# q, k and v projected from raw x, the norm applied behind the projection, and TensorE kept multiplying in three waits

## The chip, the cores and the metric

One NeuronCore of one Trainium2 chip runs the kernel, in one launch. The metric is the device time in microseconds of that launch; lower is better. "PE" is TensorE, "PEld" its weight load, "DVE" VectorE, "ACT" ScalarE, "POOL" GpSimd, "SP" SyncE, which here only issues DMAs.

## The reference, cut to what matters

One layer of a decoder block on 256 tokens of width 1024, all float32:

```
h  = x * rsqrt(mean(x*x) + eps) * norm1_g
[u | q | k | v | g_pool | g_attn] = h @ w_in          # q, k, v: 8 heads of 64
q  = rmsnorm over each head of 64 (q) * q_norm_g ;  k likewise ;  v as it is
mix = sigmoid(g_pool) * (pool_mixer(u) @ w_pool_up)
    + sigmoid(g_attn) * (stick_breaking_attention(q, k, v) @ w_attn_up)
x  = x + mix @ w_out
x  = x + MoE(rmsnorm(x, norm2_g))    # top 4 of 32 experts, each 1024 -> 2048 -> 1024
```

The per-token factor `rsqrt(mean(x*x)+eps)`, called rstd below, is one number for a whole row of h. A row of q can therefore be projected from `x * norm1_g` and scaled afterwards; and in the head norm of q and k the factor cancels except in the place of eps: with the raw projection, eps becomes eps * (mean(x*x) + eps).

## The kernel before

The kernel is one hand-ordered program. Each engine has its own list of instructions, run strictly in order, and they meet by semaphores (`wait_ge`, `then_inc`). T = 2 tiles of P = 128 tokens, KD = 8 chunks of 128 of the width (index k), S = 256 tokens.

**Precise products.** A weight block of 512 columns (`raw`, 2 MB, loaded in two halves of 1 MB with rows of 1 KB) is split in two: ACT copies it to `w_hi` in a rounded format (`split` of ACT, L545), DVE subtracts to get the rest, `w_lo` (`split` of DVE, through `tt` at L704, both inputs in SBUF). The activations are split too (`act_in[:,0]` by ACT at L556, `act_in[:,1]` by DVE at L740). PE then multiplies high by high, high by low, low by high (`mm3`, through `mm` at L1104). Blocks come in the order q, k, v, u, gp0, gp1, pool_up, ga0, ga1, attn_up, out0, out1; five `raw` buffers and two `w_hi` buffers go round, and SP loads a block when `used(b - 5, h)` says that the buffer is free.

**The start.** SP issues x in two tiles, three small gain loads (L322), block q, the pool weights, and then further blocks. ACT squares x with row sums (L534), DVE makes the mean (`mean`, L707), POOL raises it to -0.5 (`power`, L464), DVE multiplies x by rstd into `xn` (L722), PE transposes `xn` into banks 0 to 3 (L1113), ACT and DVE split the transposed tile times the gain. Then PE projects q, k, v (`project`), each half a block at a time. POOL's list is: identity, wait for the mean, `power`, then some 20 instructions that build constants (L472 to L488), a clearing of `kz` (L491), then two `power` calls for the head norms of q and k.

**Head norms.** For q and then k: ACT squares the bank (L565), DVE sums heads (L752) and forms the mean, POOL `power`, DVE multiplies (`qn`, `kn`, L704, one input in PSUM). PE transposes `qn` ahead of block v and `kn` between the halves of block v (L1173). DVE writes `qT` (L765), splits half of block u, and writes `kz` (L775); PE starts the first attention scores when `s_qk` reaches 6, that is, when `kz` is whole. Between these, DVE also makes `w_lo` of the blocks v and u.

**The rest.** PE then works through 20 units (`UNITS`), the output projection, the router, and a gather of the tokens by expert. The expert loop follows. SP loads gate and up weights in slots of 2 MB and down weights in slots of 1 MB. The first gate loads wait for `used(7, 1)` to `used(11, 1)`, since they take the place of the weight blocks; the last of those is the end of the output projection.

Of the kernel before, what the change touches and what calls it, by code (L numbers as in the profile page):

```python
# [5 lines left out]
P = 128  # L6
# [18 lines left out]
def hybrid_block_kernel(nc, x, norm1_g, w_in, q_norm_g, k_norm_g, w_pool_grp, pool_scale, w_pool_up,  # L25
# [28 lines left out]
    with ExitStack() as ctx:  # L54
# [61 lines left out]
        mix_in = nc.alloc_sbuf_tensor_at("mix_in", [P, 2, 2, PAIRS, S], F32R, offset=ring_at + PR_AT * BW * 4)  # L116
        act_in = nc.alloc_sbuf_tensor_at("act_in", [P, 2, KD, S], F32R, offset=scratch_at)
# [5 lines left out]
        out_sb = gate_ring[:, 4:8, FH:2 * FH]  # L123
        act_f = act_in[:].rearrange("p a k n -> p a (k n)").bitcast(F32)
        hT = carve(scratch, 0, KD, S)
        kz = carve(scratch, 4096, HEADS, S)
        xn = carve(scratch, 4096, T, D)
# [3 lines left out]
        spos = carve(scratch, 6912, 2, 384)  # L131
        stage_down = carve(scratch, 6144, D)[0:E]
# [65 lines left out]
        s_small, s_rw = sem("small_loaded"), sem("gains_loaded")  # L198
        s_bias = sem("biases_loaded")
# [10 lines left out]
        s_xn, s_xT, s_hTh, s_hT = sem("xn_ready"), sem("x_transposed"), sem("hT_hi"), sem("hT_ready")  # L210
# [49 lines left out]
        def used(b, h):  # L260

            if BLOCKS[b] in ("q", "k", "v"):
                return (s_first, b + 1) if h == 0 else (s_proj, 2 * b + 2)
            if BLOCKS[b] in ("out0", "out1"):
                return (s_first, b - 6) if h == 0 else (s_wo, 2 * b - 18)
# [11 lines left out]

        def pieces(b):

            n = 4 if b == 0 else 2  # L280
            before = 0 if b == 0 else 4 + 2 * (b - 1)
            return [(i * BW // n, BW // n, before + i + 1) for i in range(n)]
# [18 lines left out]
        def _(sp):  # L301
# [18 lines left out]
            for r, src in ((ROW_G1, norm1_g), (ROW_G2, norm2_g), (ROW_PS, pool_scale)):  # L320
                n = src.shape[1] // P
                sp.dma_start(rows[r:r + n, :], src[0].rearrange("(k p) -> k p", p=P)).then_inc(s_rw, 16)  # L322
            load_block(0)
# [119 lines left out]
        def _(pool):  # L443
# [49 lines left out]
            for n in range(2):  # L493
# [32 lines left out]
        def _(act):  # L526
            for r, src in ((ROW_Q, q_norm_g), (ROW_K, k_norm_g)):
                for half in range(2):
                    act.dma_start(rows[r:r + 1, half * HD:(half + 1) * HD], src).then_inc(s_rw, 16)


            for t in range(T):
                act.wait_ge(s_x[t], 16)
                last = nc.scalar.activation(hT.rearrange("p a b -> p (a b)")[:, t * D:(t + 1) * D], x_sb[:, t],  # L534
                                            ACT.Square, accum_out=tiny[:, t:t + 1])
            last.then_inc(s_sumsq, 1)

            def split(b, which=slice(0, None)):

                for lo, n, _ in pieces(b)[which]:  # L540
# [3 lines left out]
                    act.wait_ge(s_load[b % NRAW][h], 16 * (b // NRAW) + 16)  # L544
# [4 lines left out]
            split(0, slice(0, 2))  # L549
            act.wait_ge(s_cols, 1)  # L550
            act.wait_ge(s_xT, 1)
            act.wait_ge(s_mean, 1)
            for k in range(KD):
                if k == KD // 2:
                    split(0, slice(2, 3))
                nc.scalar.activation(act_in[:, 0, k, :], bank[k // 2][:, (k % 2) * S:(k % 2 + 1) * S], ACT.Copy,  # L556
                                     scale=cols[:, ROW_G1 + k:ROW_G1 + k + 1]).then_inc(s_hTh, 1)
            split(0, slice(3, 4))
            split(1)
            for n in range(2):  # L560
                for t in range(T):
# [3 lines left out]
                    nc.scalar.activation(squares[:, t], bank[PROJ[n] + t][:], ACT.Square).then_inc(s_sumsq, 1)  # L565
                split(2 + n)
            for t in range(T):
                act.wait_ge(s_proj, 5 + t)
                nc.scalar.activation(vn[:, t], bank[PROJ[2] + t][:], ACT.Copy).then_inc(s_vn, 1)

            for n, (name, j) in enumerate(UNITS):
# [31 lines left out]
                if name == "mix":  # L603
                    act.wait_ge(s_unit, n + 1)
                    for g in (2 * j, 2 * j + 1):
# [89 lines left out]
        def _(dve):  # L695
# [22 lines left out]
            dve.wait_ge(s_sumsq, 1)  # L718
            mean(0, (tiny[:, 2:4], tiny[:, 0:2]), D)
            dve.wait_ge(s_rstd, 1)  # L720
            for t in range(T):
                nc.vector.tensor_scalar(xn[:, t], x_sb[:, t], tiny[:, 4 + t:5 + t], None, ALU.mult) \  # L722
                    .then_inc(s_xn, 1)
            dve.wait_ge(s_rows, 1)
            nc.vector.tensor_copy(cols[:, 0:NROWS], bank[4][:, 0:NROWS]).then_inc(s_cols, 1)
# [9 lines left out]
            split(0, slice(0, 2))  # L735
            for k in range(KD):
                if k == KD // 2:
                    split(0, slice(2, 3))
                dve.wait_ge(s_hTh, k // 2 * 2 + 2)
# [842 lines left out]
```

## Time and profile before

| | us |
|---|---|
| median of three runs | 1103.54 (1101.73 to 1104.43) |
| the profiled execution's own time | 1101.13 |
| its span, first to last instruction | 1099.4 |
| PE busy | 1006.6 (92%) |
| DVE busy | 271.5 (25%) |
| ACT busy | 170.3 (15%) |
| POOL busy | 19.3 (2%) |
| bytes moved by DMA | 431.09 MB, mean 392 GB/s |

The shares are averages over two very different parts: some 180 us of projections, attention and router, and some 920 us of experts. What a change in the first part is worth has to be read there.

### The profile page before, as it was taken

Reading aid. Unit: us, or ns where it says so; the run is one execution under the profiler, and the core shown is the slowest. Engines: PE = TensorE matmul, PEld = TensorE weight load, DVE = VectorE, ACT = ScalarE, POOL = GpSimd, SP = SyncE. Lnnn points to the kernel's source line nnn. Section 1 sums busy time; section 2 is a strip of 40 time slices with the busy share of each in tenths; the row PEclk is TensorE's granted clock in tenths of the full one; section 3 lists DMA queues with packets and bytes.
Section 4 is the critical chain, followed back from the end, with each engine's and each line's share of the span. In section 5 each row is a group of like instructions: output and inputs, shape, how many; then the busy total and the mean of one; then the engine's idle time right before and its main releaser. Section 6 shows DMA issues by size and latency. Waiting matters only on the chain.

```text
span 1099.4 us, 14001 instructions
## 1 busy us (share of the span) xinstructions
PE 1006.6 (92%) x5709; PEld 481.7 (44%) x5709; DVE 271.5 (25%) x475; ACT 170.3 (15%) x244; POOL 19.3 (2%) x37
## 2 busy tenths in 40 slices
PE   6999998999999999999998898888888888888997
PEld 6989997333333333333333333333333233333332
DVE  5656786211111111111111111111111101111111
ACT  5477434110000000000000000000000000000001
POOL 3200001000000000000000000000000000000000
PEclk9999998999999999999999999999999999999999
DMA  9944669999999999999999999999999999999997
GB/s 316 330 128 133 233 238 374 429 423 424 425 429 426 427 426 422 426 425 427 427 427 428 427 424 427 427 425 426 427 426 426 424 426 427 426 429 426 426 425 296
DMA packets 63048, 431.09 MB, mean 392 GB/s; under 512 B 6364, under 2 KB 27376, under 8 KB 30224
## 3 DMA queue, kind: packets, MB, share of 16 engines
q1 hardware_dynamic: 63016, 430.75, 95.1%
q8 instruction: 17, 0.28, 0.1%
q14 instruction: 7, 0.06, 0.0%
q10 hardware_dynamic: 8, 0.00, 0.0%
HBM read 429.69 MB, written 1.05 MB: 392 GB/s over the span
## 4 chain that ended last, share of the span: by engine, by line
PE 49%; DMA 40%; DVE 5%; SPq 3%; issue 2%; ACT 1%; DVEq 0%
PE bank L1104 47%; DMA gate_ring<-in_w_gate_up_dram 36%; DMA down_ring<-in_w_down_dram 4%; SPq L350 2%; DVE area_x L1032 1%; PE bank L1430 1%; DVE area_x L704 1%; DVE area_x L1016 1%; DVE area_x L1017 1%; DMA raw<-in_w_in_dram 1%; SPq L414 0%; DVE area_m L704 0%; SPq L424 0%; DVE w_lo L704 0%; DVE area_x L1020 0%
## 5 line engine op out<-in xcount | busy, mean ns | idle before, releaser
L1104 PE MATMUL bank<-gate_ring,area_m 128*64 128x512 f32 x2048 | 458.9, 596 | 44.6 <-DMA gate_ring<-in_w_gate_up_dram 44.4
L1104 PEld LDWEIGHTS bank<-gate_ring,area_m 128*64 128x64 f32 x2048 | 145.3, 137 | 335.4 <-issue 258.9
L1104 PE MATMUL bank<-down_ring,area_x 128*64 128x512 f32 x1008 | 225.2, 596 | 17.4 <-DVE area_x L1032 12.2
L1016 DVE TENSOR_SCALAR area_x<-bank 128x512 f32<-128x512 f32 x28 | 19.4, 691 | 640.7 <-PE bank L1104 640.7
L1104 PEld LDWEIGHTS bank<-down_ring,area_x 128*64 128x64 f32 x1008 | 70.0, 137 | 153.7 <-issue 130.7
L1104 PE MATMUL bank<-area_m 128*128 128x128 bf16 (+5 forms) x976 | 116.2, 281 | 1.8 <-DVE area_m L704 1.1
L1104 PEld LDWEIGHTS bank<-area_m 128*128 128x128 bf16 (+4 forms) x976 | 73.5, 115 | 54.3 <-issue 49.9
L644 ACT ACTIVATE area_x<-area_x 128x512 f32<-128x512 f32 x28 | 17.6, 630 | 435.5 <-DVE area_x L1016 435.5
L652 ACT ACTIVATE area_m<-bank 64x512 f32<-64x512 f32 x56 | 33.1, 591 | 264.8 <-PE bank L1104 264.4
L1104 PE MATMUL bank<-w_hi,act_in 128*128 128x256 f32 x320 | 58.7, 284 | 1.5 <-DVE act_in L740 1.5
L1104 PE MATMUL bank<-act_in,w_hi 128*128 128x256 f32 x320 | 58.4, 284 | 0.0
L704 DVE TENSOR_TENSOR w_lo<-raw,w_hi 128x2048 fp32r<-128x2048 f32 (+1 forms) x26 | 54.5, 2122 | 7.0 <-ACT w_hi L545 6.9
L1104 PEld LDWEIGHTS bank<-w_hi,act_in 128*128 128x128 f32 x320 | 50.2, 192 | 1.9 <-DVE act_in L740 1.9
L1104 PEld LDWEIGHTS bank<-act_in,w_hi 128*128 128x128 f32 x320 | 49.8, 192 | 0.2 <-DVE area_m L835 0.2
L545 ACT ACTIVATE w_hi<-raw 128x2048 fp32r<-128x2048 f32 (+1 forms) x26 | 45.2, 1777 | 8.2 <-DMA raw<-in_w_in_dram 4.7
L1104 PE MATMUL bank<-act_in,w_lo 128*128 128x256 f32 x160 | 45.3, 283 | 0.0
L1104 PE MATMUL bank<-w_lo,act_in 128*128 128x256 f32 x160 | 45.3, 283 | 0.0
L1104 PEld LDWEIGHTS bank<-w_lo,act_in 128*128 128x128 f32 x160 | 30.7, 192 | 0.0
L1104 PEld LDWEIGHTS bank<-act_in,w_lo 128*128 128x128 f32 x160 | 30.7, 192 | 0.0
L1430 PE MATMUL bank<-ident,area_x 128*128 128x128 f32 x112 | 19.0, 292 | 8.7 <-DVE area_x L704 8.7
L1032 DVE COPY area_x<-bank 128x512 f32<-128x512 f32 x28 | 19.3, 691 | 26.3 <-PE bank L1430 26.3
L704 DVE TENSOR_TENSOR area_m<-bank,pair_gain 128x512 f32<-128x512 f32 x32 | 21.9, 683 | 5.2 <-PE bank L1104 5.2
(193 smaller groups left out, 472.1 us busy)
## 6 DMA issues: line engine op xcount, KB each, us to landing
gate_ring<-in_w_gate_up_dram SPq DMA_DIRECT2D x128, 2048.0 KB, 27.2
down_ring<-in_w_down_dram SPq DMA_DIRECT2D x126, 1024.0 KB, 21.3
raw<-in_w_in_dram SPq DMA_DIRECT2D x16, 1024.0 KB, 11.0
raw<-in_w_out_dram SPq DMA_DIRECT2D x4, 1024.0 KB, 5.6
raw<-in_w_pool_up_dram SPq DMA_DIRECT2D x2, 1024.0 KB, 11.7
raw<-in_w_attn_up_dram SPq DMA_DIRECT2D x2, 1024.0 KB, 5.1
early_down<-in_w_down_dram SPq DMA_DIRECT2D x2, 1024.0 KB, 9.4
area_x<-in_x_dram SPq DMA_DIRECT2D x2, 512.0 KB, 3.6
```

The costliest lines, as they stand in the source:

```text
L350: sp.dma_start(dst, w_gate_up[0, bass.ds(e, 1), 2 * c * P:2 * (c + 1) * P, :] .rearrange("a (p j) n -> p (a j n)", j=2)).then_inc(done, 16)
L545: nc.scalar.activation(w_hi[b % NHI][:, lo:lo + n], raw[b % NRAW][:, lo:lo + n], ACT.Copy) \
L644: nc.scalar.activation(sig, glu, ACT.Sigmoid, scale=ALPHA).then_inc(s_sig, 1)
L652: last = nc.scalar.activation(y_pair[half * SLOTS:(half + 1) * SLOTS, c * FH:(c + 1) * FH], y_b[c * SLOTS:(c + 1) * SLOTS, :], ACT.Copy)
L704: return nc.vector.tensor_tensor(o, a, b, op)
L1016: nc.vector.tensor_scalar(glu, glu_b[:], LIMIT, None, ALU.min).then_inc(s_glu, 1)
L1017: nc.vector.tensor_scalar(lin, lin_b[:], LIMIT, -LIMIT, ALU.min, ALU.max).then_inc(s_sr, 1)
L1032: nc.vector.tensor_copy(actT, t_b[:].rearrange("p (a n) -> p a n", n=P)).then_inc(s_actT, 1)
L1104: return nc.tensor.matmul(o, lhsT, rhs, start=start, stop=True, skip_group_check=True)
L1430: last = nc.tensor.transpose(t_b[:, c * P:(c + 1) * P], lin[:, lo + c % 2:lo + 2 * P:2], ident[:])
```

## The change

The edit has five parts.

1. SP issues block q in five chunks (k = 0, 1, 2-3, 4-5, 6-7; rows of 2 KB) right behind x; the gain loads go to ACT's queue, the norm1 gain with a semaphore of its own.
2. PE transposes raw x tile by tile. ACT and DVE split x times gain into a new tile `act_raw`, chunk by chunk, each behind the split of the weights of the same chunk. The squares of x come behind the second and third chunk on ACT, the mean behind the fourth chunk on DVE. `project_first` multiplies k by k, all four parts (2 tiles, 2 halves) of each k.
3. rstd as a row along the tokens: DVE puts it on a diagonal (behind the split of block k), PE multiplies by a tile of -1 into bank 1, DVE evacuates it (`rstd_rows`). The other gains are transposed there too.
4. POOL makes the normalised tile for the later blocks: four additions (high + low of `act_raw`, 128x512 each) in front of the q head norm, four multiplications by `rstd_rows` behind it. ACT rounds it (`act_in[:,0]`), DVE subtracts (`act_in[:,1]`), four instructions between the split of half of block u and `kz`. PE waits for these before the units. v is scaled by rstd when it is evacuated.
5. `run_idle`: PE multiplies the identity (128x128 f32) by itself 6 times ahead of x, 8 times behind the router, and 3 times ahead of the gather.

```
 # SP
-            for r, src in ((ROW_G1, norm1_g), (ROW_G2, norm2_g), (ROW_PS, pool_scale)):
-                ...
-            load_block(0)
+            for c, ks in enumerate(FIRST_CHUNKS):
+                sp.dma_start(raw[0][:, ks.start * BLK:ks.stop * BLK].rearrange("p (k n) -> p k n", n=BLK),
+                             w_in_b[col_of["q"]][:, ks, :]).then_inc(s_block0[c], 16)
 # POOL (its list up to here, power and constants included, is unchanged)
-            pool.wait_ge(s_xT, 1)
             nc.gpsimd.memset(kz, 0.0).then_inc(s_kz0, 1)
             pool.wait_ge(s_kz0, 1)
+            pool.wait_ge(s_hT, KD)
+            for c in range(KD // 2):
+                v = slice(2 * c * S, 2 * (c + 1) * S)
+                nc.gpsimd.tensor_tensor(normed[:, v], raw_f[:, 0, v], raw_f[:, 1, v], ALU.add).then_inc(s_norm_a, 1)
+            head_norms(0)
+            pool.wait_ge(s_spreadv, 1)
+            for c in range(KD // 2):
+                v = normed[:, 2 * c * S:2 * (c + 1) * S].rearrange("p (a n) -> p a n", n=S)
+                pool.wait_ge(s_norm_a, c + 1)
+                nc.gpsimd.tensor_tensor(v, v, rstd_rows.unsqueeze(1).to_broadcast([P, 2, S]), ALU.mult) \
+                    .then_inc(s_norm, 1)
+            head_norms(1)
 # ACT
+            for n in range(len(FIRST_CHUNKS)):
+                split(0, slice(n, n + 1))
+                for k in range(KD)[FIRST_CHUNKS[n]]:
+                    ...                                   # waits: s_cols at k = 0, s_xT at even k
+                    nc.scalar.activation(act_raw[:, 0, k, :], bank[k // 2][:, (k % 2) * S:(k % 2 + 1) * S], ACT.Copy,
+                                         scale=cols[:, ROW_G1 + k:ROW_G1 + k + 1]).then_inc(s_hTh, 1)
+                if 1 <= n <= T:
+                    ...                                   # square of x tile n - 1, with row sums
             split(1)
             for n in range(2):
                 ...                                       # squares of q, then of k
+                if n == 1:
+                    ...                                   # four act_in[:, 0] from normed, each after s_norm
                 split(2 + n)
 # DVE
+            for n in range(len(FIRST_CHUNKS)):
+                split(0, slice(n, n + 1))
+                for k in range(KD)[FIRST_CHUNKS[n]]:
+                    ...                                   # act_raw[:, 1, k]
+                if n == 1 + T:
+                    dve.wait_ge(s_sumsq, T)
+                    mean(0, (tiny[:, 2:4], tiny[:, 0:2]), D)
             split(1)
+            dve.wait_ge(s_mean, 1)
+            link(nc.vector.tensor_scalar(tiny[:, 8:10], tiny[:, 2:4], EPS, None, ALU.mult))
+            dve.wait_ge(s_rstd, 1)
+            for t in range(T):
+                last = nc.vector.tensor_scalar(rstd_diag[:, t * P:(t + 1) * P], ident[:], tiny[:, 4 + t:5 + t], None,
+                                               ALU.mult)
+            last.then_inc(s_diag, 1)
             ...
             split(3, ONE)
+            for c in range(KD // 2):
+                v = slice(2 * c * S, 2 * (c + 1) * S)
+                dve.wait_ge(s_norm_hi, c + 1)
+                tt(act_in[:, 1, 2 * c:2 * c + 2, :].rearrange("p a n -> p (a n)"), normed[:, v], act_f[:, 0, v],
+                   ALU.subtract).then_inc(s_norm_lo, 1)
 # PE
+            def run_idle(to, count):
+                for _ in range(count):
+                    mm(to[:, 0:P], ident[:], ident[:], True)
+            run_idle(bank[5], 6)
+            for t in range(T):
+                ...                                       # 8 transposes of x_sb, tile t; gain behind tile 0
+            project_first(bank[PROJ[0]:PROJ[0] + T])
+            pe.wait_ge(s_diag, 1)
+            pe.wait_ge(s_const, 5)
+            pe.wait_ge(s_rw, 16 * 4)
+            mm(bank[1][:, 0:S], minus, rstd_diag, True)
+            nc.tensor.transpose(bank[1][:, S:S + NROWS], rows[0:NROWS], ident[0:NROWS, 0:NROWS]).then_inc(s_spread, 1)
+            project(1, ..., source=raws)
+            pe.wait_ge(s_spreadv, 1)
             transposed(qn, TR[0], T)
+            project(2, ..., lambda: transposed(kn, TR[1], 2 * T), source=raws)
+            pe.wait_ge(s_norm_lo, KD // 2)
```

## Rows read from the trace of the kernel before

**Rows 1.** The page: span, DMA share in 40 slices, chain that ended last.
```profile
span 1099.4 us, 14001 instructions
DMA  9944669999999999999999999999999999999997
PE 49%; DMA 40%; DVE 5%; SPq 3%; issue 2%; ACT 1%; DVEq 0%
```
**Rows 2.** Windows around the router: length, busy (instructions) by engine, PEclk, DMA share, GB/s.
```profile
174.00:176.00 2.00, 2.00 (x20) 2.00 (x19) 0.17 (x1) 1.14 (x2) 0.08 (x1) 1.00 0.50 213
...
182.00:184.00 2.00, 0.26 (x3) 0.16 (x3) 1.97 (x6) 1.72 (x3) 1.85 (x3) 0.50 1.05 451
...
240.00:300.00 60.00, 56.77 (x298) 21.98 (x300) 8.79 (x16) 5.19 (x9) 0.00 (x0) 1.00 1.01 426
```
**Rows 3.** Chain of waits, first 180 us: start, length, what.
```profile
14.35 23.30 PE bank L1104 x192
...
38.52 5.75 PE bank L1104 x48
...
51.66 120.39 PE bank L1104 x960
```
**Rows 4.** Timeline of ACT, start of the kernel: start, length, what.
```profile
5.30 1.06 ACT L534 ACTIVATE down_ring<-area_x 128x1024 f32<-128x1024 f32 x1 [0.17 <-DMA area_x<-in_x_dram]
10.37 2.01 ACT L545 ACTIVATE w_hi<-raw 128x1024 fp32r<-128x1024 f32 x2 [3.92 <-DMA raw<-in_w_in_dram]
12.92 1.56 ACT L556 ACTIVATE act_in<-bank,cols 128x256 fp32r<-128x256 f32 x4 [0.55 <-issue]
20.40 1.92 ACT L545 ACTIVATE w_hi<-raw 128x2048 fp32r<-128x2048 f32 x1 [0.76 <-DMA raw<-in_w_in_dram]
```
**Rows 5.** Timeline of DVE, the first 51 us.
```profile
11.53 2.37 DVE L704 TENSOR_TENSOR w_lo<-raw,w_hi 128x1024 fp32r<-128x1024 f32 x2 [2.34 <-ACT w_hi L545]
13.82 1.65 DVE L740 SCALAR_TENSOR_TENSOR act_in<-bank,cols,act_in 128x256 fp32r<-128x256 f32 x4
...
22.35 2.29 DVE L704 TENSOR_TENSOR w_lo<-raw,w_hi 128x2048 fp32r<-128x2048 f32 x1 [0.38 <-ACT w_hi L545]
...
38.38 0.69 DVE L752 TENSOR_REDUCE tiny<-down_ring 128x8 f32<-128x512 f32 x1 [1.24 <-ACT down_ring L565]
39.10 0.17 DVE L707 TENSOR_SCALAR tiny<-tiny 128x16 f32<-128x16 f32 x1
42.34 1.29 DVE L704 TENSOR_TENSOR area_m<-bank,tiny 128x512 f32<-128x512 f32 x2 [3.07 <-POOL tiny L464]
...
47.07 3.09 DVE L775 TENSOR_SCALAR down_ring<-bank,cols 64x512 f32<-64x512 f32 x4
```
**Rows 6.** Timeline of POOL.
```profile
6.88 0.71 POOL L464 TENSOR_TENSOR tiny<-tiny 128x2 f32<-128x2 f32 x1 [5.22 <-DVE tiny L707]
7.66 0.20 POOL L472 MEMSET area_m<- 128x128 bf16 x1
...
14.61 1.82 POOL L491 MEMSET down_ring<- 128x2048 f32 x1
27.90 2.92 POOL L464 TENSOR_TENSOR tiny<-tiny 128x16 f32<-128x16 f32 x1 [11.47 <-DVE tiny L707]
```
**Rows 7.** POOL's lines 460 and 518: durations in ns, min/median/max, first and last start.
```profile
L460 POOL TENSOR_SCALAR_AFFINE_SELECT item_sel<-item_sel x3: 205/757/1004, 12.1 to 14.1; 32x32 bf16<-32x32 bf16 x3
L518 POOL TENSOR_TENSOR area_m<-down_ring,area_m x4: 662/746/845, 181.0 to 183.2; 128x256 bf16<-128x256 f32 x4
```
**Rows 8.** Timeline of DVE around the selection: the same kind of instruction twice.
```profile
183.24 0.65 DVE L704 TENSOR_TENSOR area_m<-area_m 128x16 f32<-128x16 f32 x1
...
189.63 0.62 DVE L704 TENSOR_TENSOR area_m<-area_m 128x16 f32<-128x16 f32 x2
```
**Rows 9.** Timeline of PE: transposes of x, and the wait behind the router.
```profile
9.15 3.68 PE L1113 MATMUL bank<-ident,down_ring 128*128 128x128 f32 x16 [2.92 <-DVE down_ring L722]
...
183.38 0.21 PE L1104 MATMUL bank<-area_m,below_bf 128*128 128x32 bf16 x1 [2.87 <-DVE area_m L922]
```

More of the change, by code:

```diff
@@ L276, in hybrid_block_kernel @@
                  14: (9, BOTH), 15: (10, ONE)}
+        FIRST_CHUNKS = [slice(0, 1), slice(1, 2)] + [slice(k, k + 2) for k in range(2, KD, 2)]
         def pieces(b):
-            n = 4 if b == 0 else 2
-            before = 0 if b == 0 else 4 + 2 * (b - 1)
-            return [(i * BW // n, BW // n, before + i + 1) for i in range(n)]
+            if b == 0:
+                return [(ks.start * BLK, (ks.stop - ks.start) * BLK, i + 1) for i, ks in enumerate(FIRST_CHUNKS)]
+            before = len(FIRST_CHUNKS) + 2 * (b - 1)
+            return [(i * HW, HW, before + i + 1) for i in range(2)]
         def unit_wait(eng, n):
@@ L526, in _ @@
         def _(act):
+            act.dma_start(rows[ROW_G1:ROW_G1 + KD, :], norm1_g[0].rearrange("(k p) -> k p", p=P)).then_inc(s_g1, 16)
+            for r, src in ((ROW_G2, norm2_g), (ROW_PS, pool_scale)):
+                n = src.shape[1] // P
+                act.dma_start(rows[r:r + n, :], src[0].rearrange("(k p) -> k p", p=P)).then_inc(s_rw, 16)
             for r, src in ((ROW_Q, q_norm_g), (ROW_K, k_norm_g)):
[L528 to L536, printed above, removed]
+                act.dma_start(rows[r:r + 1, :].rearrange("o (h d) -> o h d", d=HD),
+                              src.unsqueeze(1).to_broadcast([1, 2, HD])).then_inc(s_rw, 16)
             def split(b, which=slice(0, None)):
-                for lo, n, _ in pieces(b)[which]:
+                for lo, n, number in pieces(b)[which]:
                     h = lo // HW
@@ L716, in _ @@
             link(nc.vector.memset(tiny[:, 7:8], 0.0))
[L718 to L723, printed above, removed]
             dve.wait_ge(s_rows, 1)
-            nc.vector.tensor_copy(cols[:, 0:NROWS], bank[4][:, 0:NROWS]).then_inc(s_cols, 1)
+            nc.vector.tensor_copy(cols[:, 0:KD], bank[4][:, 0:KD]).then_inc(s_cols, 1)
             dve.wait_ge(s_cols, 1)
@@ L768, in _ @@
             split(3, ONE)
+            for c in range(KD // 2):
+                v = slice(2 * c * S, 2 * (c + 1) * S)
+                dve.wait_ge(s_norm_hi, c + 1)
+                tt(act_in[:, 1, 2 * c:2 * c + 2, :].rearrange("p a n -> p (a n)"), normed[:, v], act_f[:, 0, v],
+                   ALU.subtract).then_inc(s_norm_lo, 1)
             dve.wait_ge(s_tr, 2)
@@ L1135, in _, with raws, project_first, project @@
             HB = BLK // 2
-            def project(b, banks, ready, done, between=None):
+            def raws(k, cols_at, n):
+                return act_raw[:, 0, k, cols_at:cols_at + n], act_raw[:, 1, k, cols_at:cols_at + n]
+            def project_first(banks):
+                for k in range(KD):
+                    pe.wait_ge(s_hT, k + 1)
+                    if k < 2 or k % 2 == 0:
+                        pe.wait_ge(s_lo, k + 1 if k < 2 else k // 2 + 2)
+                    for t in range(T):
+                        for h in range(2):
+                            last = mm3(banks[t][:, h * HB:(h + 1) * HB], raws(k, t * P, P), weights(0, h, k * HB, HB),
+                                       k == 0 and h == 0)
+                        if k == KD - 1:
+                            last.then_inc(s_proj, 1)
+            def project(b, banks, ready, done, between=None, source=acts):
                 for t, k in [(t, k) for k in range(KD) for t in range(T)]:
```

122 lines of the change are left out of this document (69 added, 53 removed).

## The prediction

> **What bounds the kernel now.** First the page's 40 slices and its chain [rows 1]. DMA is full in the first two slices, half idle to about slice 6, and full from there to the end; the chain is half PE, 40% DMA. So there are two parts with different limits, and the chain of waits [rows 3] says which holds where: PE runs as one piece of chain from 14.35, with small breaks, and from 51.66 for 120.39 us without any. Up to the end of the output projection (about 175.8) the time is PE's, and whatever moves the start of the first attention scores (51.66) moves it all. Then the windows [rows 2]: at 174 to 176 DMA is at 0.50, because the last gate slots come free only when the output projection is done; from there it is at 1.01 to 1.05 and 426 GB/s, with PE nearly idle (0.26 of 2 us, at 182 to 184) as well as with PE busy. The experts are a stream of weights at a rate that PE doesn't set. So a microsecond gained or lost before 175.8 arrives at the end whole, and one between 176 and the experts arrives as nothing, as long as DMA has work queued, and it does.
>
> The question is therefore one number: when does PE start the scores, 51.66 before.
>
> **PE's start.** Take C as the time when the first chunk of block q (256 KB) is there. It can't be before x, whose second tile is there at 5.30, nor after 10.37, when 1 MB was there [rows 4]. A quarter of that stretch gives 6.6, and I take it, as the first quarter of the same bytes in the same order. From C the two lists run so: ACT rounds 512 columns (0.55, from 1.92 for 2048 and 1.0 for 1024), makes k = 0 (0.39, a quarter of 1.56), the same for k = 1, squares a tile of x (1.15 with its sum), rounds 1024 (1.0), two k (0.78), squares the second tile (1.15), rounds 1024 (1.1 with the handover); DVE subtracts 1024 (1.2, half of 2.37), two k (0.82, from 1.65 for four), and makes the mean (0.2) [rows 4, 5]. That is 9.3 us: the mean is ready at 15.9, where before it was ready ahead of 6.88 [rows 6]. PE starts k = 0 at C + 2.4 = 9.0 rather than 14.35. It then waits for each chunk; k = 4 is ready at 15.3, and from there four k of 1.44 us (12 matmuls of 0.12: 192 in 23.30 [rows 3]) bring block q to its end at 21.1, 4.8 us ahead of the 25.9 of before (14.35 and half of 23.04).
>
> **What comes next is late.** Block k needs its second half from memory, which was there at 20.40 [rows 4]. Without the gain loads ahead and with longer rows I take 19.6 (bounds 19.3 and 20.4). ACT 1.92, DVE 2.29 [rows 4, 5]: 23.8. Only behind this does DVE write the diagonal (three small instructions, 0.6), and PE waits for it before block k: 24.4, the multiplication by -1 and the transposed gains 0.5: 24.9. Block k ends at 24.9 + 11.5 = 36.4, against 37.5. Of 4.8 us gained 1.1 are left.
>
> **POOL's list.** POOL waits for the mean first, as before, and its constants and the clearing of `kz` stand behind it, as before: they took from 7.66 to 16.43 (14.61 + 1.82), 8.77 us [rows 6]. Before, they ran from 7 to 16 and nobody waited. Now: power to 16.8 (0.71 and the handover), constants to 25.6. Then four additions of 128x512. The nearest row is 0.66 to 0.85 for 128x256 [rows 7]; bounds are 0.66 (if size did nothing) and 1.5 (twice the median), and I take 1.25, twice 0.66 less the fixed part. 5.0 us: 30.6. Then power for q, 2.92 [rows 6]: 33.6. `qn` 1.3 [rows 5]: 34.9. Before, `qn` was done at about 32.
>
> DVE then subtracts the two halves of v, 2.29 each: 37.2 and 39.5. PE starts v at 37.3 (36.4 and eight transposes, 0.87) against 38.52: still 1.2 ahead. But DVE reduces k's squares only behind both halves: 2 x 0.69 and the mean, begun at 41.0. From the mean's start at 39.10 to the end of `kn` (42.34 + 1.29) it was 4.53 us: 45.5. From `kn` to the end of `kz` (47.07 + 3.09 = 50.16) it was 6.53 [rows 5], and the four new subtractions of 128x512 stand in that list: a quarter of 2.29 and its fixed part, 0.62 each, 2.5 us. `kz` is whole at 54.5, and PE starts the scores at 54.6. PE itself would be there at about 52.3 (`kn` at 45.5, transposes, 5.75 for v's second half). Against 51.66 that is +2.9, if POOL and DVE don't disturb each other.
>
> **They do.** Three selects of the same size on POOL take 205, 757 and 1004 ns [rows 7], the long ones beside DVE's subtractions from 11.53 [rows 5]; a 128x16 product on DVE takes 0.65 beside POOL's last subtraction and half of 0.62 with POOL idle [rows 7, 8]. So an instruction that reads SBUF on POOL and one with two SBUF inputs on DVE hold each other up. POOL lost 0.8 + 0.55 = 1.35 us beside 2.37 us of DVE, 57%. In the new order the constants lie beside block k's subtractions (4.58 us): 2.6 lost, of which 1.35 are already in the 8.77, so 1.25 more. The four multiplications lie beside the two halves of v: each half finds one multiplication of 1.25 in progress, 2.5 at most, and by the same 57% 1.4. Together 2.65: the scores start at 57.2, **+5.6**.
>
> The Trainium skill (SBUF — State Buffer, section Who interferes with whom) goes further than the share that I took: a DVE instruction with two SBUF inputs and a GpSimd one that reads SBUF exclude each other for a whole instruction. The 1004 and 205 ns agree. What it gives as a price is worked out as a rival from the rows.
>
> **Edits priced at nothing.** Six identity products ahead of x: PE has nothing to do from about 1.6 to 4. At 0.23 each, as the transposes at the start (3.68 for 16 [rows 9]), they take 1.4, at twice that 2.8, and the first transposes are not what C waits for. Eight behind the router: 1.8 to 3.7 us in a wait of 2.87 [rows 9]; where they are longer, the ranks come up to 0.8 later, and three more ahead of the gather up to 0.7. DMA hides this (full in [rows 2]); without that cover it would cost 1.5. A full instead of a half clock (0.50 at 182 to 184 [rows 2]) can give back as much, and DMA hides that too. Gain loads on ACT's queue: ACT has nothing before x. ACT's four roundings lie in its wait for PE.
>
> **The sum.** The profiled execution took 1101.1 (span 1099.4 and 1.7 around it); with 5.6 it would take 1106.7. The median of the runs is 2.4 higher, 1103.5: forecast 1109.1.
>
> **Rivals.**
> (a) POOL is quicker than priced, and nothing is left but the subtractions in DVE's list. With additions at 0.66 (2.4 less) and no mutual hindrance the 2.9 come to 0.5. The floor is PE's own: k ends at 36.4, `kn` 6.1 later as before (37.5 to 43.63), then 6.53 + 2.5: 51.6, no change. For it: POOL's rows are of another form. Against: the lengthened selects. Time 1103.4 to 1106.8. Chance 0.26.
> (b) Full exclusion: block k's subtractions stop POOL wholly (4.58 less 1.35, 3.2), the power behind the mean waits for the fourth chunk's subtraction (1.2), the halves of v wait 2.5: 6.9 on top of 2.9, +9.8: 1113.3. For it: 1004 ns. Against: POOL's clears don't read. Chance 0.12.
> (c) The other side: POOL and DVE keep up and block k isn't late. That takes its second half there by 16.9 instead of 20.40: then the diagonal doesn't hold PE at 21.1, k ends at 33.1, `kn` at 39.2, `kz` at 48.3: -3.4, 1100.1. It decides from the point where POOL's additions are done by 26. DMA, full from 2 us on, speaks against both. Chance 0.04.
> (d) The identity products do what they say and the experts, not the stream, set the end: then up to 2.9 us of the wait and half clock come off at the end. Against: 426 GB/s with PE waiting. On top of (a), 1101. Chance 0.02.
>
> **How the numbers follow.** The forecast (+3.5 to +8) has 0.56. A difference of 0.3% is 3.3 us, about what a measurement of this kernel can tell from none. Slower: 0.56 and 0.12, 0.68. Within: 0.26. Faster: 0.06. The range leaves out the top of (b) and most of (c) and (d): 1103.8 to 1112.8. The forecast's own range is 1107 to 1111.5.
>
> **What would show it.** Block q's first product near 9 and its end near 21; PE waiting for DVE's diagonal from 21 to 24; POOL's `kz` clear ending at 25 to 28, its additions near 1.25 us and its q power ending at 34 to 36; `kz` by DVE ending at 54 to 58; PE waiting there; DMA at 426 GB/s from 180 on and the experts as long as before. I am wrong if the scores start before 52, or if the difference at the output projection's end is not the one at the end of the kernel.

## The result and the profile after

The changed kernel takes 1111.72 us (median of 4 runs, 1109.26 to 1111.96) against 1103.98 us before: 7.7 us more, a ratio of 1.007 with a 95% interval of 1.0057 to 1.0083. Forecast were 1109.1 us and a range of 1103.8 to 1112.8: the direction and the range hold, the size was 2.1 us short (5.6 forecast, 7.7 measured), and the median lies 0.2 us above the narrower range of 1107 to 1111.5.

The page after, first the span and the lines of DMA share and chain that answer to [rows 1], and the granted clock:

```profile
span 1109.8 us, 14108 instructions
PEclk9899999999999999999999999999999999999999
DMA  9932759999999999999999999999999999999996
PE 46%; DMA 40%; DVE 5%; SPq 3%; issue 3%; POOL 2%; ACT 1%; POOLq 0%; DVEq 0%
```

POOL, which was in no chain before, now has 2% of it. The chain of waits of the kernel after, in order of time (start, length, what), from the mean to the scores:

```profile
15.90 0.09 DVE tiny L747
...
16.13 1.55 POOL tiny L477
...
18.79 1.89 POOL area_m L473
...
21.01 2.31 POOL area_m L473
...
26.28 1.82 POOL down_ring L503
...
33.21 2.89 POOL tiny L477
...
37.40 5.57 DVE w_lo L744 x2
...
44.32 1.23 DVE tiny L799 x2
...
45.62 2.90 POOL tiny L477
...
51.86 7.24 PE bank L1160 x48
59.12 0.69 ACT area_m L607
...
59.96 120.38 PE bank L1160 x960
```

From the mean to q's power (36.1) the chain is POOL's list alone. PE's piece of 120.38 us answers to the 120.39 of [rows 3] and starts at 59.96 instead of 51.66: +8.30. It is as long as before, so the end of the output projection moved by the same 8.3 us. Three windows of the kernel after (columns as in [rows 2]), two at the turn to the experts and one over the experts, show the same hole in DMA 8 us later and the same stream:

```profile
184.00:186.00 2.00, 2.00 (x20) 1.92 (x18) 1.88 (x2) 1.16 (x3) 0.62 (x4) 1.00 0.68 139
...
190.00:192.00 2.00, 0.99 (x11) 0.80 (x11) 1.93 (x5) 1.93 (x2) 2.00 (x4) 1.00 1.02 434
...
200.00:1080.00 880.00, 806.74 (x4181) 305.74 (x4177) 138.43 (x267) 63.26 (x110) 0.00 (x0) 1.00 1.01 426
```

The span grew by 10.4, more than 8.3: 2.1 us came behind the output projection. The profiled execution of before (1101.13) was at the low end of its runs (1101.3 to 1106.2 over all comparisons), the one after (1111.83) at its median. The medians differ by 7.7. How well start and end agree is taken up behind the experiments.

POOL's timeline after, against [rows 6, 7]:

```profile
16.13 1.54 POOL L477 TENSOR_TENSOR tiny<-tiny 128x2 f32<-128x2 f32 x1 [14.47 <-DVE tiny L747]
...
18.09 0.29 POOL L473 TENSOR_SCALAR_AFFINE_SELECT area_m<-area_m 128x128 bf16<-128x128 bf16 x1
...
18.79 1.88 POOL L473 TENSOR_SCALAR_AFFINE_SELECT area_m<-area_m 128x128 bf16<-128x128 bf16 x1
...
21.01 2.30 POOL L473 TENSOR_SCALAR_AFFINE_SELECT area_m<-area_m 128x128 f32<-128x128 f32 x1
...
28.18 5.03 POOL L509 TENSOR_TENSOR normed<-act_raw 128x512 f32<-128x512 f32 x4
33.17 2.92 POOL L477 TENSOR_TENSOR tiny<-tiny 128x16 f32<-128x16 f32 x1
36.17 9.21 POOL L522 TENSOR_TENSOR normed<-normed,down_ring 128x512 f32<-128x512 f32 x4
```

and DVE's, against [rows 5]:

```profile
15.89 1.22 DVE L744 TENSOR_TENSOR w_lo<-raw,w_hi 128x1024 fp32r<-128x1024 f32 x1
...
18.10 2.43 DVE L744 TENSOR_TENSOR w_lo<-raw,w_hi 128x2048 fp32r<-128x2048 f32 x1 [0.21 <-ACT w_hi L572]
20.87 2.29 DVE L744 TENSOR_TENSOR w_lo<-raw,w_hi 128x2048 fp32r<-128x2048 f32 x1 [0.34 <-ACT w_hi L572]
...
37.40 5.57 DVE L744 TENSOR_TENSOR w_lo<-raw,w_hi 128x2048 fp32r<-128x2048 f32 x2
```

Lay the two over each other. The power that begins at 16.13 ends at 17.67, and takes 1.54 for what took 0.71: DVE's subtraction stands from 15.89 to 17.11. The select at 18.79 ends at 20.67 with DVE's subtraction (18.10 + 2.43 = 20.53), the next, at 21.01, ends at 23.31 with the next subtraction (20.87 + 2.29 = 23.16). The select at 18.09, which began just ahead of the subtraction at 18.10, took 0.29, and there it is the subtraction that is 0.14 us longer. Later both lose: four multiplications take 9.21 (the additions, with the same size and nothing beside, 5.03), and v's two subtractions 5.57 instead of 4.5. ACT rounds each product as soon as it is there, and so tells when each multiplication ended:

```profile
37.47 0.63 ACT L601 ACTIVATE act_in<-normed 128x512 fp32r<-128x512 f32 x1 [0.30 <-POOL normed L522]
40.85 0.63 ACT L601 ACTIVATE act_in<-normed 128x512 fp32r<-128x512 f32 x1 [2.75 <-POOL normed L522]
44.16 0.63 ACT L601 ACTIVATE act_in<-normed 128x512 fp32r<-128x512 f32 x1 [2.67 <-POOL normed L522]
45.41 0.63 ACT L601 ACTIVATE act_in<-normed 128x512 fp32r<-128x512 f32 x1 [0.62 <-POOL normed L522]
```

The second and the third came 3.4 and 3.3 us behind the one before: 1.25 of their own and a subtraction of 2.29, less some 0.2. The fourth, with no subtraction beside it, came after 1.25.

### The profile page after: what moved, and what is told of

Its sections match the earlier page's. It is cut to its first block, busy times and chain, and to the rows that moved or that the text cites. A ratio compares the mean times of both kernels' runs of the same rounds, so it can differ in the third digit from the quotient of the medians.

```text
span 1109.8 us, 14108 instructions
## 1 busy us (share of the span) xinstructions
PE 1017.5 (92%) x5746; PEld 489.8 (44%) x5746; DVE 276.2 (25%) x485; ACT 172.9 (16%) x249; POOL 35.9 (3%) x45
## 4 chain that ended last, share of the span: by engine, by line
PE 46%; DMA 40%; DVE 5%; SPq 3%; issue 3%; POOL 2%; ACT 1%; POOLq 0%; DVEq 0%
PE bank L1160 44%; DMA gate_ring<-in_w_gate_up_dram 35%; DMA down_ring<-in_w_down_dram 4%; SPq L363 2%; DVE area_x L1088 1%; PE bank L1512 1%; DVE area_x L744 1%; DVE area_x L1072 1%; DVE area_x L1073 1%; POOL tiny L477 1%; DVE w_lo L744 1%; DMA raw<-in_w_in_dram 1%; DVE area_m L744 0%; POOL area_m L473 0%; SPq L427 0%
## 5 line engine op out<-in xcount | busy, mean ns | idle before, releaser
L744 DVE TENSOR_TENSOR w_lo<-raw,w_hi 128x2048 fp32r<-128x2048 f32 (+2 forms) x27 | 56.0, 2095 | 7.1 <-ACT w_hi L572 7.0
L572 ACT ACTIVATE w_hi<-raw 128x2048 fp32r<-128x2048 f32 (+2 forms) x27 | 45.7, 1717 | 7.5 <-DMA raw<-in_w_in_dram 3.9
L1160 PE MATMUL bank<-w_hi,act_raw 128*128 128x256 f32 x192 | 38.5, 300 | 2.9 <-DVE act_raw L773 1.8
L1160 PEld LDWEIGHTS bank<-w_hi,act_raw 128*128 128x128 f32 x192 | 32.7, 208 | 3.4 <-DVE act_raw L773 2.1
L1160 PE MATMUL bank<-w_lo,act_raw 128*128 128x256 f32 x96 | 28.6, 297 | 0.0
L1160 PE MATMUL bank<-w_hi,act_in 128*128 128x256 f32 x128 | 23.4, 284 | 0.0
L1160 PE MATMUL bank<-mix_in,w_hi 128*128 128x256 f32 x128 | 23.1, 283 | 0.0
```

The source lines that it names most:

```text
L744: return nc.vector.tensor_tensor(o, a, b, op)
L1160: return nc.tensor.matmul(o, lhsT, rhs, start=start, stop=True, skip_group_check=True)
```

## The experiments

My theory: the start of the scores sets the time; it is held by POOL's list, which begins at a mean that now comes 9 us later, and by POOL and DVE holding each other up. The rivals: DVE's own longer list; the clock of PE and the identity products; the stream of weights. The runs measured are given as time (median), ratio to the kernel before with its interval, and start of the scores in the profiled execution (before 51.66, after 59.96).

**e1: the constants first.** POOL's list of the changed kernel, the wait moved behind the constants:

```
-            pool.wait_ge(s_mean, 1)                       # ahead of mask_bf
-            power(tiny[:, 4:6], tiny[:, 2:4], T).then_inc(s_rstd, 1)
-            pool.wait_ge(s_rstd, 1)
...
+            pool.wait_ge(s_mean, 1)                       # behind item_table, ahead of the clearing of kz
+            power(tiny[:, 4:6], tiny[:, 2:4], T).then_inc(s_rstd, 1)
+            pool.wait_ge(s_rstd, 1)
             nc.gpsimd.memset(kz, 0.0).then_inc(s_kz0, 1)
```

> The changed kernel with GpSimd's constants ahead of its wait for the mean (the clearing of kz stays behind it). Theory (GpSimd's list, begun only at the mean, sets the start of the scores): its additions start near 20 instead of 28.2 us, collide with the subtractions of block k, q's power ends near 31 instead of 36.1, and the scores start near 54.6 instead of 59.96; the time falls by about 5 us, still some 3 above the kernel before. Rival (DVE's own list with its four more subtractions sets it): scores start moves less than 1 us. Rival (the stream of expert weights took the time): start moves, the time does not.

1109.23 us, 1.0059 (1.0042 to 1.0076), scores at 57.32. Of 5.4 us expected at the scores 2.6 came; in the time, the interval overlaps the changed kernel's (1.0057 to 1.0083), so what this run shows it shows by its trace. DVE's timeline of this run shows where the rest went:

```profile
21.05 2.81 DVE L744 TENSOR_TENSOR w_lo<-raw,w_hi 128x2048 fp32r<-128x2048 f32 x1 [0.50 <-ACT w_hi L572]
23.78 1.24 DVE L783 TENSOR_SCALAR tiny<-tiny 128x2 f32<-128x2 f32 x1
25.05 2.48 DVE L786 TENSOR_SCALAR down_ring<-ident,tiny 128x128 f32<-128x128 f32 x2
```

The three instructions that make the diagonal took 3.7 us; after the change they took 0.8 (0.25 and 0.55). POOL's additions now lie beside them. So an instruction that scales a tile, with one input in SBUF, is held up as well, and each small one takes as long as a whole addition (1.24). Block k's first product came at 28.97 instead of 24.76, and its first 3 us ran with PE's clock at half (0.50 to 31 us), so that block k's end and not POOL held the mean of k. POOL's place in time is confirmed as a cause (q's power ended 3.8 us sooner, at 32.25); its rival, DVE's own list, expected less than 1 us.

**e2: POOL's arithmetic cut to 8 columns** for each of the eight instructions; the rest of the normalised tile is a constant, and the blocks from u on compute from that.

```
             link(nc.gpsimd.memset(tiny[:, 6:7], -0.5))
+            link(nc.gpsimd.memset(normed[:], 1.0))
...
+                w = slice(2 * c * S, 2 * c * S + 8)
-                nc.gpsimd.tensor_tensor(normed[:, v], raw_f[:, 0, v], raw_f[:, 1, v], ALU.add).then_inc(s_norm_a, 1)
+                nc.gpsimd.tensor_tensor(normed[:, w], raw_f[:, 0, w], raw_f[:, 1, w], ALU.add).then_inc(s_norm_a, 1)
...
-                nc.gpsimd.tensor_tensor(v, v, rstd_rows.unsqueeze(1).to_broadcast([P, 2, S]), ALU.mult) \
+                nc.gpsimd.tensor_tensor(v[:, :, 0:4], v[:, :, 0:4],
+                                        rstd_rows[:, 0:4].unsqueeze(1).to_broadcast([P, 2, 4]), ALU.mult) \
```

> The changed kernel with GpSimd's four additions and four multiplications cut to 8 columns each, so most of the normalised tile stays a constant and the blocks from u on compute from that. It prices GpSimd's arithmetic with its mutual blocking; constants stay late. Theory: q's power ends at 31.1 instead of 36.1, v's two subtractions take 4.5 instead of 5.57, kn is ready at 43.3 instead of 49.8, the scores start at 52.7 instead of 59.96, the time is about 7 us lower. Rival (DVE's longer list is the price): less than 2 us lower.

1104.84 us, 1.002 (1.001 to 1.0031), scores at 53.07. The arithmetic of POOL, with all that hangs on it, is worth 6.9 us at the start of the scores. DVE's lines of this run:

```profile
33.38 4.48 DVE L747 TENSOR_TENSOR w_lo<-raw,w_hi 128x2048 fp32r<-128x2048 f32 x2
...
42.59 1.29 DVE L747 TENSOR_TENSOR area_m<-bank,tiny 128x512 f32<-128x512 f32 x2 [3.01 <-POOL tiny L477]
...
47.31 2.49 DVE L747 TENSOR_TENSOR act_in<-normed,act_in 128x512 fp32r<-128x512 f32 x4
49.72 3.09 DVE L834 TENSOR_SCALAR down_ring<-bank,cols 64x512 f32<-64x512 f32 x4
```

v's subtractions are back at 4.48 and `kn` is ready at 43.9, as before (43.63). What is left over the kernel before, 1.4 us, is the four new subtractions of DVE: with their 2.49 us `kz` is whole at 52.81 instead of 50.16, and before, 1.5 us passed between `kz` and the scores (51.66), which waited for v on PE and ACT, so that only a part of it comes out. That is the rival's share, and a small one.

**e3: the multiplications last.** POOL's list only:

```
             head_norms(0)
-            (four multiplications)
             head_norms(1)
+            (four multiplications)
```

> The changed kernel with GpSimd's four multiplications behind k's power instead of ahead of it. Theory of exclusion for a whole instruction: v's two subtractions take 4.5 instead of 5.57 and k's mean is ready at 43.6 instead of 45.55, so kn comes 2 us sooner; the multiplications then run from 46.6 beside the subtraction of half of u, and the scores start near 57.5, 2 to 2.5 us sooner; time 2 us lower. Rival (they only share bandwidth, nothing is excluded): the subtractions stay near 5.5 us or move to another place with the same sum, scores start within 0.5 us of 59.96.

1115.92 us, 1.0121 (1.0104 to 1.0137), scores at 63.12: a miss, 3.2 us later instead of 2.5 sooner. The expected part happened; this run's DVE:

```profile
38.36 4.48 DVE L744 TENSOR_TENSOR w_lo<-raw,w_hi 128x2048 fp32r<-128x2048 f32 x2
...
55.16 2.29 DVE L744 TENSOR_TENSOR w_lo<-raw,w_hi 128x2048 fp32r<-128x2048 f32 x1 [4.92 <-ACT w_hi L572]
```

The subtractions of v take 4.48, not 5.57, and `kn` came 0.9 us sooner (48.92 for 49.84), although q's power ended 1.0 us later here. But the last row waited 4.92 us for ACT: in ACT's list the four roundings of `act_in`, which wait for the multiplications, stand ahead of the split of block u, and I had left that queue out. The blocking is confirmed, with the DVE figures of this run; the order is worse for another reason. PE's piece behind the start is 1.7 us longer here (122.11 for 120.38), since PE had waited for `kz` and began at the half clock.

**e4: the kernel before, made late.** 33 products of the identity on PE in front of the units:

```
             pe.wait_ge(s_vn, T)
+            for _ in range(33):
+                mm(bank[7][:, 0:P], ident[:], ident[:], True)
```

> The kernel before with 33 products of the identity put on TensorE right in front of the attention units, about 8.3 us at 0.25 each, and nothing else. Theory (up to the output projection everything follows TensorE, then a weight stream at a fixed rate): the whole 8.3 us arrives at the end, 1112 us. Rival (slack in the stream swallows part of it): 1104 to 1108 us, and the rise of the changed kernel has another source.

1111.25 us, 1.0073 (1.0057 to 1.0090), +8.5 us, for 7.45 us of products (53.58 to the first score at 61.03). The delay arrives whole within the interval (6.3 to 9.9 us), so the rise of the changed kernel needs no second source. This profile also shows something of the kernel before; its first products of block q:

```profile
14.45 0.58 PE L1104 MATMUL bank<-w_hi,act_in 128*128 128x256 f32 x1 [1.50 <-DVE act_in L740]
```

It takes 0.58 where the profiled execution of before has 0.39 for the same first product (at 14.35), and in the windows of this run (16 to 18, columns as in [rows 2])

```profile
16.00:18.00 2.00, 2.00 (x11) 2.00 (x11) 2.00 (x5) 2.00 (x5) 0.00 (x0) 1.00 1.10 347
```

PE does 11 products, against 19 in a window at full rate. The 1.9 us by which this run was late ahead of its added products (53.58 for 51.66) come from there. The rate is that of the stretches which the record gives as 0.50, 1.2 GHz, though the column says 1.00 here; I go by the count.

**e5: without the identity products**, all three `run_idle` calls taken out of the changed kernel.

> The changed kernel without the three groups of identity products. Theory (they are hidden, DMA covers the router and TensorE waits for GpSimd and VectorE at the start): scores start within 0.5 us of 59.96, gather slower by about 1.2 us at the half clock, time within 0.1% of the changed kernel's 1111.7. Rival (they cost or give time): without them 1 to 3 us less, or more.

1110.49 us, 1.0064 (1.0044 to 1.0084), scores at 59.60. The gather took 5.27 us instead of 2.88, and neither shows in the time: the interval overlaps the changed kernel's wholly. The products neither made the loss nor gave anything that these runs can tell.

**e6: the quick part of the change in the kernel before.** The norm stays in its place.

```
 # SP, instead of the gain loads and load_block(0); ACT waits for each piece, gain loads on ACT's queue
+            for i in range(4):
+                h, c = i // 2, i % 2
+                sp.dma_start(raw[0][:, i * BW // 4:(i + 1) * BW // 4].rearrange("p (k n) -> p k n", n=BLK // 2),
+                             w_in_b[col_of["q"]][:, 4 * c:4 * c + 4, h * BLK // 2:(h + 1) * BLK // 2]) \
+                  .then_inc(s_block0[i], 16)
 # PE
             pe.wait_ge(s_const, 1)
+            for _ in range(24):
+                mm(bank[5][:, 0:P], ident[:], ident[:], True)
```

> The kernel before, its norm in its place, with only this: gain loads on ScalarE's queue, block q in four loads of 512 KB right behind x, and 24 products of the identity on TensorE ahead of the first transposes. In the run with the late scores the first products of q ran at the half clock and cost 1.7 us more than in the profiled run of the kernel before. Theory (TensorE's start is worth its whole amount as long as GpSimd's list isn't touched): transposes of x take 1.9 instead of 3.7 us, the first product of q at about 12 instead of 14.35, the scores start at 49.3 instead of 51.66, time 2 to 3 us below the kernel before. Rival (block k's arrival or the head norms hold TensorE anyway): scores start above 51, no gain.

1100.79 us (11 runs), 0.9976 (0.9967 to 0.9985), scores at 50.43: faster than both kernels. PE's first lines of this run, against the first of [rows 9]:

```profile
1.55 7.98 PE L1112 MATMUL bank<-ident 128*128 128x128 f32 x48 [1.55 <-POOL ident L462]
...
9.63 1.97 PE L1123 MATMUL bank<-ident,down_ring 128*128 128x128 f32 x16
...
13.10 0.39 PE L1112 MATMUL bank<-w_hi,act_in 128*128 128x256 f32 x1 [1.50 <-DVE act_in L748]
```

16 transposes take 1.97 instead of 3.68. The first product of q comes at 13.1, not at 12 as expected, since the transposes began 0.5 later and the 1.5 us between them and the first product stayed; so the scores start 1.2 us sooner and not 2.4. The time fell by more than these 1.2 us, 2.6 by the ratio. That would fit if many executions of the kernel before have the late start of e4 and none of these has it, but only the profiled ones have a trace. The runs lie within 1.8 us (1100.25 to 1102.02); those of the kernel before beside them within 4.4 (1101.8 to 1106.2).

**e7: constants first, and the additions held back until the diagonal is written**:

```
 # POOL, on top of e1
             pool.wait_ge(s_hT, KD)
+            pool.wait_ge(s_diag, 1)
```

> The changed kernel with GpSimd's constants ahead of its wait for the mean, as in the first experiment, and its four additions held back until VectorE has written the diagonal. Theory (in the first experiment the additions held up block k's subtraction and the diagonal by 5 us of TensorE's start): the diagonal is ready at 23.9, block k starts at 25 instead of 30, q's power ends near 32, the scores start near 55.2; time 4 to 5 us below the changed kernel. Rival (the loss there was the clock alone): scores start near 57.3 again.

1107.52 us, 1.0035 (1.0021 to 1.0049), scores at 55.04, 4.2 us below the changed kernel. The diagonal is ready at 23.9 again, its three instructions take 0.6, the multiplications still 9.2. It confirms what held e1 back, and this time the interval lies clear of the changed kernel's. The piece of PE behind the start is 122.03 us here instead of 120.38: PE had waited from 52.8 on, and began at the half clock.

**e8: the diagonal ahead of block k's split** on DVE, in the changed kernel.

> The changed kernel with VectorE writing the diagonal ahead of the split of block k. Theory (GpSimd's list holds the start of the scores, TensorE's own start is not on the path): block k starts about 1 us sooner, the scores start within 0.6 us of 59.96, no change in time. Rival (TensorE's wait for the diagonal is on the path): scores and time 1 us or more sooner.

1111.51 us, 1.0073 (1.0053 to 1.0094), scores at 59.30. No change in the time, but the edit did not do what I wanted of it: block k's first product came at 24.78, against 24.76 in the changed kernel. The diagonal was ready at 18.6, but block q ended only at 24.1 instead of 23.0, since PE ran at the half clock for longer (windows 0.50, 0.50 and 0.54 from 10 to 16 us; 0.69, 0.50 and 0.96 in the changed kernel). So the run shows that the slower first products cost nothing; it does not test a sooner block k. That PE's own start is not on the path is shown by PE's wait of 4.14 us for `kn` in the changed kernel, and by e1, where block k began 4.2 us later and the scores 2.6 us sooner.

**e9: everything reordered.** On top of e1 and e8:

```
 # POOL: power for q, 4 additions, 2 multiplications, power for k, 2 multiplications
 # ACT
-                (four roundings of act_in), split(2 + n)
+                split(2 + n), (four roundings of act_in)
 # DVE
-            split(3, ONE), (four subtractions for act_in), (kz)
+            (kz), split(3, ONE), (four subtractions for act_in)
 # PE
-            pe.wait_ge(s_norm_lo, KD // 2)                # ahead of the first scores
+                if n == 0:                                # behind them, ahead of the first unit
+                    pe.wait_ge(s_norm_lo, KD // 2)
```

> The changed kernel with its lists reordered by what the runs showed: GpSimd's constants first, q's power ahead of the additions, two multiplications ahead of k's power and two behind; the diagonal ahead of block k's split; ScalarE rounds block u ahead of the normalised tile; VectorE writes kz ahead of u's half and the four new subtractions, and TensorE waits for these behind the first scores. Theory (the idea costs what GpSimd's 10 us of arithmetic and its blocking add to two lists, even in the best place): scores start near 51.4, the first unit about 1 us later, time within 0.2% of the kernel before. Rival (the order alone was at fault and the start gained 4.8 us comes out): 2 us or more below the kernel before.

1106.53 us (8 runs), 1.0025 (1.0015 to 1.0036), scores at 54.47. Better by 5.2 us than the changed kernel and still slower than before: the rival is out, and the theory had the scores 3.1 us too soon. The additions now lie beside v's subtractions. POOL and DVE of this run:

```profile
29.30 9.21 POOL L517 TENSOR_TENSOR normed<-act_raw 128x512 f32<-128x512 f32 x4
...
40.99 2.90 POOL L477 TENSOR_TENSOR tiny<-tiny 128x16 f32<-128x16 f32 x1
```

```profile
30.53 5.58 DVE L749 TENSOR_TENSOR w_lo<-raw,w_hi 128x2048 fp32r<-128x2048 f32 x2
...
37.76 2.04 DVE L804 TENSOR_SCALAR tiny<-tiny 128x8 f32<-128x8 f32 x2
```

The sum of 9.21 and 5.58 is that of the change with its multiplications (9.21 and 5.57), and k's mean, two tiny instructions, took 2.04 instead of 0.36. The four additions or four multiplications cost about the same wherever there are two subtractions beside them. A clearing holds a small scaling up as well; at the start of this run POOL's clearing of `kz` lies beside the first instruction of the diagonal, two columns, which takes 0.16 in e7 and e8:

```profile
17.67 1.81 POOL L503 MEMSET down_ring<- 128x2048 f32 x1
```

```profile
17.73 1.77 DVE L787 TENSOR_SCALAR tiny<-tiny 128x2 f32<-128x2 f32 x1
```

What holds the scores here is not `kz`, which is whole at 49.5, but PE. It waits 2.34 us for `kn`, which is ready at 45.21 (43.63 before); k's mean ended at 39.80, and k's power began only at 40.99, behind POOL's additions and first two multiplications. Then v's second half takes 7.26 us instead of 5.76, at a granted clock of 0.50 from 47 to 49. Identity products in this wait were not tried.

**e10 and e11: the two halves of e6.** The loads alone, and the 24 products alone, in the kernel before.

> The kernel before with the gain loads on ScalarE's queue and block q in four loads, without any identity products. Theory: the transposes of x stay at 3.7 us and the half clock can still fall on the first products of q, so the scores start between 51.2 and 53.5; time within 0.1% of the kernel before. Rival (the loads were what gained 3 us): about 1101.

> The kernel before with 24 products of the identity ahead of the first transposes and nothing else. Theory: transposes take 1.9 us and the first products of q run at the full clock in every run; q starts near 13.4 because block q's first half lands as before, scores start near 50.7; time 2 to 3 us below the kernel before. Rival (the products only help with the earlier loads): less than 1 us.

The loads alone: 1103.76 us (11 runs), 1.0 (0.9991 to 1.001), scores at 53.87, somewhat above the 53.5 expected. The products alone: 1102.90 us (12 runs), 0.999 (0.9981 to 0.9999), their runs from 1100.4 to 1104.2: a miss, 1 us where I had expected 2 to 3. Its profiled execution (1100.66) has the transposes at 1.96 and the scores at 50.78. Together 0.9976. The traces show a part of this only: with the loads alone PE is at the half rate for the first products (0.58 in its profile), and with the products alone the first product of q waits for the split of block q and comes at 13.46, 0.36 us behind e6. That is less than the 1.5 us between the two ratios. Why the median of the products alone lies 2 us above its own profiled execution is open, and with it what the earlier loads add.

**e12: e6 with the products behind the router as well.**

> The kernel of e6 (loads and 24 products in the kernel before) with eight more products behind the router and three ahead of the gather. Theory (DMA covers all behind the output projection): gather 1.2 to 2.4 us quicker, time as e6, 1100.8, within 0.1%. Rival (the clock behind the router is worth its time): 1 to 2 us below e6.

1100.88 us (11 runs), 0.998 (0.997 to 0.999), scores at 50.34: as e6. The gather took 2.88 us instead of 4.69. What PE gains behind the output projection arrives as nothing, as [rows 2] say.

## Why the prediction was right, and short by a third

**Right: the frame, to about 2 us.** The difference at the end is that at the start of the scores: 8.3 us there and at the end of the output projection, 7.7 between the medians, and 8.5 for 7.45 in e4. Behind the output projection neither a faster gather (e12) nor a slower one (e5) shows. What is left open is small: from the end of the output projection to the end of the span it took 927.4 to 928.9 us in the six traces of the kernel before and its variants, 928.1 to 931.4 in the eight of the changed one. And the kernel before starts its scores 1.9 to 2.2 us later in two of its variants' traces (e4, and e10 with 53.87, whose execution was at 1103.5), so that 8.3, taken from its early start, may be more than the medians have. No run settles either.

**Right: PE's start and its uselessness.** Chunk at 7.3 (6.6 forecast), mean at 15.98 (15.9), first product at 9.74 (9.0), diagonal 23.9 (24.4), block k from 24.76 (24.9). The mean is right by two errors that cancel: the chunk came 0.7 us later, and the lists behind it took 8.7 us instead of 9.3. Block q ended at 23.0 and not at 21.1, since PE fell to the half clock there (11 products and a granted clock of 0.50 from 12 to 14 us), which I had not forecast; the diagonal at 23.9 covered it. That nothing of this is worth anything as long as POOL is late is shown by PE's wait for `kn` and by e1.

**Right: POOL's list as the holder, and its unhindered prices.** Additions 5.03 (5.0 forecast), power 2.92, the clearing 1.81. e2 takes the arithmetic away, and with it the hindrance and PE's long wait, and gets 6.9 of 8.3 us back.

**Mis-sized: the mutual hindrance.** I priced it at 57% of the time that both overlap, 2.65 us in all. From the mean to the end of the clearing it took 12.1 us (15.98 to 28.1) where I had 10.95. The power behind the mean lost 0.8, which I had set to nothing, and two selects lost 1.6 and 2.0, 3.6 where I had 2.6. Against this stands 0.7 that the constants of the kernel before had lost beside DVE's scaling of x (a select took 0.54 for 0.29, a clearing 0.63 for 0.20); I had left it in the 8.77, and it did not come again.

With handovers I was 1.3 us short at the end of `qn` (36.15 against 37.49). The two halves of v then lost 1.1 (5.57) where I had 1.4, and k's mean began 0.7 us behind the forecast (43.65 against 44.32). But the mean itself took 1.22 instead of 0.36: from its start to the end of `kn` it was 5.5 us for 4.5. That mean I had not listed as an instruction that could be held up at all; e1 (0.8 to 3.7 us for the diagonal) and e9 (2.04) show that it can. At the end of `kn` I was 1.7 us short (48.15 against 49.84).

The rival (b), full exclusion of any two such instructions, gave +9.8 from the same rows: it has the mechanism right and overshoots. It put 6.9 us of hindrance on a `kz` at 54.5, which came 4.3 later (58.77), since only one of the two halves of v waited for a multiplication (1.1 and not 2.5), and since a clearing passes beside a subtraction (0.20 at 18.44, inside the subtraction from 18.10). The Trainium skill (SBUF — State Buffer, section Who interferes with whom) says that whoever is first holds the shared ports for its whole instruction; the selects that end with DVE's subtraction in the rows of after agree.

**Missing: PE going cold in its own new wait.** PE waited 4.14 us for `kn`. The granted clock then was 0.50 (columns as in [rows 2]):

```profile
50.00:52.00 2.00, 2.00 (x10) 2.00 (x11) 2.00 (x3) 0.00 (x0) 0.00 (x0) 0.50 1.09 353
```

The eight transposes of `kn` took 1.97 instead of 1.03, v's second half 7.24 instead of 5.75. PE was ready at 59.1 and, with v's evacuation, at 59.96, 1.2 us behind `kz` (58.77); these 1.2 us are what the slower clock cost in the end. With this and the 1.7 above, the 57.2 of the forecast become 59.96 (the list behind `kn` took 0.1 less than I had). I had priced this wait by its length alone.

**The edits priced at nothing** cost nothing: e5 and e12.

**The rivals.** (a), POOL quicker than priced, falls with the additions at 1.26 each. (d), the experts and not the stream set the end, falls with e5 and e12. (c), a faster start, isn't reached by any order that I tried (e1, e7, e8, e9). A faster start comes out when the norm stays in its place: e6, 0.9976.

## What to carry to other kernels

Before moving arithmetic to GpSimd "beside" other work, lay its list over VectorE's: what counts is when the list begins, what stands ahead in it, and which instructions on both sides work in SBUF, the tiny ones that others wait for above all. A wait on TensorE costs its length and can cost the slower clock behind it: waits of 4.43 us (e1), 4.14 (the changed kernel) and 2.34 (e9) did here, one of 2.68 (e7) did not. And where a stream bounds the rest of the kernel, add up only what lies ahead of it: 24 idle products and a load in quarters there gave 0.24% (e6), and 11 products behind it nothing (e12).

## What the runs showed of the hardware that was not expected

- Scalings on VectorE with one input in SBUF are held up by GpSimd's additions: one of two columns takes 1.24 us instead of 0.25 and two of a 128x128 tile 2.48 instead of 0.55 (e1), two of eight columns 2.04 instead of 0.36 (e9).
- GpSimd's clearing of 128x2048 (1.81) held up such a scaling of two columns too (1.77 for 0.16, e9), but not a subtraction with two inputs in SBUF: beside one both kept their lengths (1.81 and 2.29, e1).
- Where two sets of such instructions meet they alternate, one for one: four of 1.25 on GpSimd beside two of 2.29 on VectorE end after 9.2 us, the sum of both (5.0 + 4.5), less 0.3. VectorE's two took 5.57: only the second waited.
- The kernel before has two starts. In some executions its first products of q run at half the rate (11 instead of 19 in 2 us, e4 and e10), 1.9 us in all in e4. In the three traces with 24 products of the identity ahead of the transposes (e6, e11, e12) the first products ran at the full rate, and the transposes took 1.96 to 1.97 us for 3.68; whether all executions do so is not shown.
- The granted clock is recorded as 1.00 in such a stretch at the very start; the spacing of the products tells the rate there.
